# Two unread 64-row matmuls behind the spread of r in three FFN norms of a two-layer trunk

### What is the reference?

```python
def rmsnorm(x, g):
    xf = x.astype(jnp.float32)
    y = xf * lax.rsqrt(jnp.mean(xf * xf, axis=-1, keepdims=True) + EPS)
    return (y * g.astype(jnp.float32)).astype(x.dtype)

def swiglu(x, w_gate, w_up, w_down):
    a = jnp.einsum('bsd,df->bsf', x, w_gate)
    u = jnp.einsum('bsd,df->bsf', x, w_up)
    return jnp.einsum('bsf,fd->bsd', jax.nn.silu(a) * u, w_down)

for l in range(DEPTH):
    x = x + 0.5 * swiglu(rmsnorm(x, ffn1_norm[l]), ffn1_w_gate[l], ffn1_w_up[l], ffn1_w_down[l])
    x = x + hybrid_mixer(rmsnorm(x, mix_norm[l]), ...)
    x = x + 0.5 * swiglu(rmsnorm(x, ffn2_norm[l]), ffn2_w_gate[l], ffn2_w_up[l], ffn2_w_down[l])
return rmsnorm(x, final_norm)
```

### What does the change do?

Behind the spread of r in the FFNs other than the first, TensorE gets two matmuls of the identity's first 64 rows with itself, which write 128 columns of bank 1. Nobody reads them; the unit that comes next in bank 1 begins with `start=True` and overwrites them.

```diff
                     split_ready(2, t)
                     up_tile(tiles(0)[:, 0, :], 2, 0)
                     spread_r(5 * l + 4 * f, rs_y)
+                    half_rows(1)
                     up_tile(tiles(0)[:, 1, :], 2, 1).then_inc(unit_done, 1)
                     up(0, t + 1, 1)
```

### What did one profiled run look like?

The page is one execution under the profiler, slowest core; times in us unless marked ns, Lnnn a source line. Parts: engine busy times, 40 slices in busy tenths (PEclk is TensorE's granted clock), DMA queues, the critical chain, the costliest instruction groups (busy, mean ns, idle before and its releaser), DMA issues.

```text
span 922.5 us, 19279 instructions
## 1 busy us (share of the span) xinstructions
PE 914.4 (99%) x8100; PEld 907.6 (98%) x8100; DVE 606.2 (66%) x723; ACT 455.7 (49%) x527; POOL 3.5 (0%) x7
## 2 busy tenths in 40 slices
PE   9999999999999999999999999999999999999997
PEld 9999999999999999999999999999999999999996
DVE  7755565688768665555685555567797685565554
ACT  7544443468756444444554444445685644444443
POOL 0000000000000000000000000000000000000001
PEclk9999999999999999999999999999999999999999
DMA  8765665664356655655556665665623676655631
GB/s 285 243 225 182 201 204 186 185 181 120 90 169 220 223 187 183 199 191 200 182 186 212 192 194 182 198 209 142 211 65 92 228 229 189 215 188 183 197 121 46
DMA packets 131191, 169.16 MB, mean 183 GB/s; under 512 B 3440, under 2 KB 116944, under 8 KB 131152
## 3 DMA queue, kind: packets, MB, share of 16 engines
q1 hardware_dynamic: 130576, 167.96, 57.2%
q10 hardware_dynamic: 576, 0.66, 0.2%
HBM read 167.55 MB, written 1.05 MB: 183 GB/s over the span
## 4 chain that ended last, share of the span: by engine, by line
PE 97%; DMA 1%; DVE 0%; SPq 0%; ACT 0%; POOL 0%; POOLq 0%; issue 0%
PE ps L401 31%; PE ps L403 30%; PE ps L402 30%; PE ps L673 1%; PE ps L660 1%; DMA resid<-in_xt 1%; PE ps L522 1%; PE ps L530 0%; PE ps L538 0%; PE ps L793 0%; PE ps L495 0%; PE ps L489 0%; PE ps L755 0%; PE ps L732 0%; PE ps L481 0%; PE ps L775 0%
## 5 line engine op out<-in xcount | busy, mean ns | idle before, releaser
L1153 DVE TENSOR_TENSOR wlo<-raw,whi 128x2048 fp32r<-128x2048 f32 x157 | 351.2, 2238 | 234.2 <-ACT whi L880 234.1
L401 PE MATMUL ps<-xhi,whi 128*128 128x256 f32 x1584 | 438.7, 277 | 0.0
L402 PE MATMUL ps<-xlo,whi 128*128 128x256 f32 x1584 | 437.3, 276 | 0.0
L403 PE MATMUL ps<-xhi,wlo 128*128 128x256 f32 x1584 | 437.3, 276 | 0.0
L880 ACT ACTIVATE whi<-raw 128x2048 fp32r<-128x2048 f32 x157 | 294.1, 1873 | 129.1 <-PE ps L403 128.6
L401 PEld LDWEIGHTS ps<-xhi,whi 128*128 128x128 f32 x1584 | 297.4, 188 | 0.6
L403 PEld LDWEIGHTS ps<-xhi,wlo 128*128 128x128 f32 x1584 | 297.4, 188 | 0.0
L402 PEld LDWEIGHTS ps<-xlo,whi 128*128 128x128 f32 x1584 | 297.4, 188 | 0.0
L401 PE MATMUL ps<-h_parts,whi 128*128 128x256 f32 x768 | 212.3, 276 | 0.0
L402 PE MATMUL ps<-h_parts,whi 128*128 128x256 f32 x768 | 212.2, 276 | 0.0
L403 PE MATMUL ps<-h_parts,wlo 128*128 128x256 f32 x768 | 212.1, 276 | 0.0
(11 more groups left out here) (173 smaller groups left out, 544.4 us busy)
## 6 DMA issues: line engine op xcount, KB each, us to landing
raw<-in_ffn_w_down SPq DMA_DIRECT2D x44, 1024.0 KB, 4.9
raw<-in_ffn_w_gate SPq DMA_DIRECT2D x42, 1024.0 KB, 5.4
raw<-in_ffn_w_up SPq DMA_DIRECT2D x42, 1024.0 KB, 5.4
raw<-in_w_in SPq DMA_DIRECT2D x12, 1024.0 KB, 5.2
raw<-in_w_in SPq DMA_DIRECT2D x8, 512.0 KB, 4.5
raw<-in_w_out SPq DMA_DIRECT2D x8, 512.0 KB, 4.7
raw<-in_w_in SPq DMA_DIRECT2D x2, 1088.0 KB, 5.2
raw<-in_w_out SPq DMA_DIRECT2D x8, 256.0 KB, 3.7
```

The costliest lines, as they stand in the source:

```text
L401: pe.matmul(o, w_hi, x_hi, start=start, stop=False, skip_group_check=True)
L402: pe.matmul(o, w_hi, x_lo, start=False, stop=False, skip_group_check=True)
L403: return pe.matmul(o, w_lo, x_hi, start=False, stop=stop, skip_group_check=True)
L1153: nc.vector.tensor_tensor(lo, r, h.bitcast(F32), ALU.subtract).then_inc(lo_done, 1)
```

### How long did it take before?

| | |
|---|---|
| median of 3 runs | 925.46 us (924.49 to 925.49) |
| profiled execution, its own time | 924.28 us |
| its span in the profile | 922.5 us |
| TensorE busy | 914.4 us (99% of the span) |
| VectorE busy | 606.2 us (66%) |
| ScalarE busy | 455.7 us (49%) |
| chain that ended last | TensorE 97%, DMA 1% |
| mean granted TensorE clock | 0.999 of full speed |

### What was expected?

TensorE, never waiting at the spreads, was taken as the bound: 0.64 + 0.02 = 0.66 us at each of three places, 1.98 us in all, gives 925.46 + 1.98 = 927.4 us, between 926.0 and 928.1 us.

### Faster or slower?

New time over old: 1.0024, so close to no change.

| | before | after |
|---|---|---|
| median of 20 executions | 924.85 us | 926.83 us |
| lowest to highest | 923.94 to 937.99 us | 926.13 to 928.25 us |
| ratio, after to before | | 1.0024 (95% interval 1.0018 to 1.0030) |
| span of the profiled execution | 922.5 us | 925.1 us |

The change costs 0.24%, which is 2.2 us of 924.85 (1.7 to 2.8 by the interval); the two medians differ by 1.98 us. The ratio leaves out the one execution of the kernel before that took 937.99 us; the experiments show the trace of one like it.

What follows compares the result with a forecast made beforehand.

Steps and rivals of the forecast that it cites:

- The cost of a place: At each of the three later spreads: 0.64 us for the pair plus an estimated 0.02 us for the switch back, 0.66 us.
- The 0.64 us of the sum: TensorE time of an existing pair behind other transposes, from its start at 263.44 to the next matmul at 264.08.
- The slow pace isn't there to be cured: Behind the last spread matmuls take 0.111 us each, against 0.118 ahead of an existing pair, so no gain there.
- argument for the other side: In 925.4 us runs one stretch behind a spread turns slow; pairs prevent it, giving back 1.2 us: 926.2 us, not measurably slower.

### Why was the prediction right, and where a step of it missed?

**The direction and the size.** The prediction was 927.4 us, 1.98 us up, because two matmuls were put three times into a queue that never waits. The kernel took 926.83 us, and the ratio of 1.0024 makes that 2.2 us up; the line of 0.2% by which the prediction told "slower" from "the same" lies inside the interval (0.18 to 0.30%). The main cause is the one it named: TensorE is the path that sets the end and has no idle time there, so every pair arrives whole. The trace of the changed kernel shows 0.83 us more at each of three places, 2.49 us, of the 2.6 us by which the spans differ. With the pair issued twice each place grew by another 0.46 us and the span by 1.4 us, three times as much: no slack takes any of it. That the two medians differ by 1.98 us, the very figure forecast, is luck, since the three places cost 0.5 us more than was summed.

**The cost of a place was sized too small: 0.66 us predicted, 0.83 us measured.** The 0.64 us of the sum was read from the start of an existing 64-row pair to the next matmul. That misses what stands ahead of the pair: the profile of the changed kernel shows the weight load of the 64 rows idle for 0.17 us behind the transposes. The same gap could be read in the trace of before, where the weight load of the existing pair at 263.44 us has 0.17 us of idle time ahead of it; an interval that begins at the new instruction leaves it out. The right one begins at the last row that both kernels have. With 128 rows in place of 64 the gap is gone, the weights begin to load 0.11 us before their matmul (293.92 against 294.03 us), and a place costs 0.46 us. The Trainium skill, "TensorE: Matmul & The Clock Gate", section "The mechanism", says that TensorE pulls a weight load ahead of running matmuls where the row groups don't conflict or where the load goes to the background buffer. The trace agrees for the 128-row pair; the 64-row load behind 128-row matmuls was not pulled ahead in any place of the change. Half the rows were not half the price either: a place with two 128-row matmuls cost 0.46 us, and a second 64-row pair directly behind a first one 0.46 us too. The same page of the Trainium skill, section "Why this matters for your kernels", says that a single matmul of 32 rows takes as long as one of 128; the trace agrees, for 64 rows.

**"The slow pace isn't there to be cured" was true of the profiled execution and not of the kernel.** The prediction read 112 matmuls in 12.40 us behind the last spread, 0.111 us each (0.1133 by starts, since such a count holds matmuls that began before the window), and took the quick pace for a property of the place. It is a property of the execution. In another profiled execution of the kernel before, of 937.57 us, two of the three later FFNs run at 0.1178 us a matmul instead of 0.1133, with the clock granted in full. On that chip 10 of 29 executions of the kernel before took 930.3 us or more, and all 12 of the changed kernel stayed between 926.3 and 928.3 us. So the pairs do what the prediction's argument for the other side supposed: they keep the later FFNs out of the slow pace. One trace of the changed kernel shows it at work, with 0.1178 us a matmul ahead of the first of the three spreads and 0.1133 behind its pair. On another chip 12 of 17 executions of the kernel before took 930.2 us or more, with a median of 933.05 us, and the kernel with the pair issued twice had a median of 928.3 us there. In the executions that give the ratio the kernel before lies at 923.9 to 925.5 us, where its profiled execution has the quick pace in every FFN; there was nothing to prevent, and only the price is left.

**The argument for the other side had the right mechanism and the wrong size.** It supposed that in the longer runs of the kernel before one stretch falls into the slow pace and that the pairs prevent it, and it gave back 1.2 us for that, the distance between executions of 925.4 and 924.3 us. That distance isn't the pace: an FFN with 1536 matmuls at the slow pace costs 1536 x 0.0045 = 6.9 us (6.8 us by the first and last starts in two profiled kernels), and the times of the kernel before go up in such steps, near 924, 931, 938 and 945 us. One execution of 951.05 us lies a step higher than three FFNs can explain; it was not profiled. By these figures, as an estimate, a pair for 0.83 us is repaid where an FFN would be slow more often than about once in eight executions (0.83 / 6.8).

**What the rivals came to.** With 128-row pairs at the same three places all three FFNs were slow and the kernel took 945.5 us; with the 64-row pair put behind them it took 928.0 us. So at these places it isn't extra float32 work or a delay that sets the pace, but the 64-row pair as the last of it. The traffic of the DMA engines doesn't go with the pace: from 320 to 340 us their share was 0.64 at the slow pace with the 128-row pairs and 0.65 at the quick one in the changed kernel. Without the pairs that the kernel before already has in its mixers, it took 944.7 us, where the kernel before had a median of 933.05 us on the same chip: there a pair saves far more than it costs. What decides the pace where no pair stands is open. In four traces the slow pace began at the square sums of a later FFN, in one of these also at a 128-row pair, and without the mixers' pairs it went on from the output projection of the mixer into the FFN; no run here tried to force it.

### What carries over to other kernels?

Where one engine is the whole path, read the price of an added instruction from the last row that stays the same to the first that stays the same, idle time included, and not from its own start. A trace is one execution: before a remedy is called useless because the trace doesn't show the illness, look at the scatter of the times, and whether it comes in steps that equal a whole stage at another pace. A change that costs a little in every execution and removes such steps looks slower in a comparison of undisturbed runs and can have the better median where the steps are frequent.

### What did the runs show of the hardware?

The same split matmuls of 256 columns run at one of two paces, 0.1133 or 0.1178 us, at a granted clock of 1.00 (the level of 2.4 GHz) in every window shown and with no idle time; the pace holds for whole stretches of 1536 matmuls. Changes were seen next to other kinds of matmul, float32 ones or a change of which operand is the weight, and around waits for data in the first FFN: in the profiled execution of 937.57 us the matmuls there are 0.1178 us apart until 9.87 us and 0.1133 from 10.95 us on, with 0.22 us of idle time between.

A pair of unread 64-row float32 matmuls as the last of a float32 group was followed by the quick pace at all 12 places of the change in the four profiled executions that have it, in 2 of them out of the slow pace; the pairs that the mixers have were followed by it 14 times out of 14, 12 of these out of the slow pace. Half the rows alone do not do it: the group in the mixer that ends with matmuls of 64 rows and 64 weight columns (240.81 us in the trace of before) was followed by 0.1178 us 16 times out of 16. Which property of the pair counts, its 128 weight columns, that there are two matmuls, or what stands behind it, no run here separates.

In the mixer the pace also changes, in both directions, where a projection in which x is the weight is followed by the output projection, in which the weights stay and the activations move: in the trace of before from 0.1133 us (252.74 to 256.82, 36 steps) to 0.1177 us (256.82 to 262.35, 47 steps), in the kernel with 128-row pairs in the three FFNs, second layer, from 0.1178 us (718.26 to 722.50, 36 steps) to 0.1133 us. What in the engine this is, no run here shows.
